# Two more weight places in layer two, and the last two experts' third matrices moved behind all others

## What was changed

Layer two gets two more places in `arena`, which grows by one place (8 KB in each partition), while the space for dynamic DMA descriptors is set to 8192. `hrow` now lies on `sg`, the sorting buffer `work` on the same place too, and the gate rows, the final gain and the squares' buffer move; the final gain is loaded by SyncE behind the last weight instead of by GpSimd ahead of the experts. The order of the last loads becomes gate 15, up 14, up 15, down 14, down 15 at the end (before: up 14, gate 15, down 14, up 15, down 15), and the products follow it. The sums of the last two experts go to all eight banks of `psum`: expert 14's are opened between the second and third unit of down 15, and expert 15's are added on them there. The last loads are issued in the order given by `expert_loads`, and the core of the diff is:

```diff
-    arena = sb("arena", [P, 25360])
+    arena = sb("arena", [P, 25360 + SLOT])
...
-    spare = [area(MOE1 + 1536, D), area(MOE1, D)]
+    last_onehot = area(MOE1 + 1536, NX * P)
+    last_yg = area(MOE1 + 512, 512)
+    END_BANKS = [(1, 3), (5, 7), (0, 4), (6, 2)]
...
-    hrow = [area(BIG + 13056, F), area(MOE1 + 3072, 512)]
-    yg = [area(BIG + 14080, D), area(MOE1 + 3584, 512)]
-    work = [area(BIG + 16384, 2 * P), area(MOE1 + 4096, 2 * P)]
-    g2row = [area(BIG + 16640, D), area(MOE1 + 4352, 512)]
-    fgain = area(BIG + 16384, D)
+    hrow = [area(BIG + 13056, F), sg[1]]
+    yg = [area(BIG + 14080, D), area(MOE1 + 3072, 512)]
+    work = [area(BIG + 16384, 2 * P), area(MOE1 + 2560, 2 * P)]
+    g2row = [area(BIG + 16640, D), area(MOE1 + 3840, 512)]
...
-    EXTRA = [LATE, [BIG + 10240, BIG + 12288, BIG + 14336] + LATE[0:4]]
-    EARLY = [0, 3]
+    EXTRA = [LATE, [BIG + 11536 + SLOT * n for n in range(4)] + LATE[0:4] + [BIG + 9488]]
+    EARLY = [0, 4]
...
+    def expert_loads(l, e):
+
+        if l == DEPTH - 1 and e >= NE - 2:
+            return [(1, e), (0, e + 1), (1, e + 1)] if e == NE - 2 else [(2, e - 1), (2, e)]
+        return ([(0, 0)] if e == 0 else []) + [(1, e)] + ([(0, e + 1)] if e < NE - 1 else []) + [(2, e)]
...
+                    if l == DEPTH - 1 and m == TURN[l] - 1:
+                        for j in range(2):
+                            sp.wait_ge(*LS[l](f"stn{j}", 16 * len(range(j, nq(l), 2))))
...
+        sp.wait_ge(free, spent(where[("exp", DEPTH - 1)]) + FGAIN_UNIT + 1)
+        sp.dma_start(fgain, norm_final.rearrange("(a n) -> a n", a=1).broadcast_to([P, D])).then_inc(s_nf, 16)
...
-                product(e, DOWN, 6, latent_mid, context_mid)
+                if not last or e < NE - 2:
+                    product(e, DOWN, 6, latent_mid, context_mid)
             e = NE - 1
-            product(e, UP, 4, latent_in(1), context_in(1), (lambda e: to_tokens(e - 1, 0)) if last else None)
             if last:
-                to_tokens(e - 1, 1)
-            turn_gated(e)
+                product(e - 1, DOWN, 4, latent_in(1), context_in(1))
+                turn_gated(e)
+                product(e, UP, 6, latent_mid, context_mid)
...
-                product(e, DOWN_LAST, 6, latent_mid, context_mid)
-                to_tokens(e, 0)
-                to_tokens(e, 1)
...
+                def one_before(e):
+
+                    pe.wait_ge(*L("yg", e))
+                    pe.wait_ge(*L("ad", 2 * (e - 1)))
+                    for blk in range(NX):
+                        for h in range(2):
+                            if END_BANKS[blk][h] != 2:
+                                end_sum(blk, h, yg[l], onehot, True, False)
+
+                product(e, DOWN_LAST, 2, last_in, context_mid, one_before)
+                pe.wait_ge(*L("yg", e + 1))
+                for blk in range(NX):
+                    for h in range(2):
+                        if END_BANKS[blk][h] == 2:
+                            end_sum(blk, h, yg[l], onehot, True, False)
+                        ins = end_sum(blk, h, last_yg, last_onehot, False, True)
+                    if blk % 2:
+                        ins.then_inc(L["sa"], 1)
                 continue
...
             if last:
-                summed(e - 1, 0)
-            gated(e, unit_no(l, e, UP + 4))
-            if last:
-                summed(e - 1, 1)
-            hidden_out(e)
+                gated(e, unit_no(l, e - 1, DOWN + 4))
+                hidden_out(e, last_mid)
+                rows_out(e - 1, unit_no(l, e, UP + 4))
...
-    nc = bacc.Bacc("TRN2", target_bir_lowering=False, num_devices=1)
+    nc = bacc.Bacc("TRN2", target_bir_lowering=False, num_devices=1, dynamic_dma_scratch_size=8192)
```

More of the change, by code:

```diff
@@ L177, in build_program @@
     xs = [[area(BIG + 5120 + 8 * CAP * n, 8, CAP) for n in range(2)], [area(MOE1 + 8 * CAPX * n, 8, CAPX) for n in range(2)]]
+    last_mid = area(MOE1, 4, P)
     hTs = [area(BIG + 5120 + 16 * CAP, 6, P), area(MOE1 + 16 * CAPX, 4, P)]
     LATE = [SLOT * n for n in range(6)]
-    EXTRA = [LATE, [BIG + 10240, BIG + 12288, BIG + 14336] + LATE[0:4]]
-    EARLY = [0, 3]
+    EXTRA = [LATE, [BIG + 11536 + SLOT * n for n in range(4)] + LATE[0:4] + [BIG + 9488]]
+    EARLY = [0, 4]
     assert DEPTH == 2
@@ L302, in long_place @@
         return arena[:, at:at + SLOT], extra_landed[x], 16 * (turn + 1 + loads)
+    spare = [long_place(DEPTH - 1, UNITS_E * (NE - 2) + 9 + n)[0][:, 0:D] for n in range(2)]
+    FGAIN_UNIT = UNITS_E * (NE - 2) + 8
+    fgain = long_place(DEPTH - 1, FGAIN_UNIT)[0][:, 0:D]
     def spent(n):
@@ L358, in build_program @@
     last_lat = sem("last_latents_down")
-    last_yg = sem("last_latents_gated")
+    lat_yg = sem("last_latents_gated")
     ahead_mm = sem("ahead_rows_summed")
@@ L568, in row_n, with sums_at @@
         return h_n[t % 2] if l == DEPTH - 1 else o_n[t % 2]
-    def sums_at(part, blk, h, e=None):
-        return (0, 2, 4, 6)[2 * (blk % 2) + h] if part and e == NE - 1 else 1 + 4 * (blk % 2) + 2 * h
+    def sums_at(blk, h):
+        return 1 + 4 * (blk % 2) + 2 * h
     def rows_landed(l, t):
@@ L698, in _ @@
             for e in range(NE):
-                for which, expert in ([(0, 0)] if e == 0 else []) + [(1, e)] + (
-                        [(0, e + 1)] if e < NE - 1 else []) + [(2, e)]:
+                for which, expert in expert_loads(l, e):
                     load_long(which, expert, m)
@@ L812, in _ @@
             if l == DEPTH - 1:
-                pool.wait_ge(*L("x1", nq(l)))
-                pool.dma_start(fgain, norm_final.rearrange("(a n) -> a n", a=1).broadcast_to([P, D])
-                               ).then_inc(s_nf, 16)
                 pool.wait_ge(*L("lg", nq(l)))
@@ L1072, in _ @@
                 act.wait_ge(*L("stn0", 16 * len(range(0, nq(l), 2))))
+                act.wait_ge(*L("stn1", 16 * len(range(1, nq(l), 2))))
             act.activation(g2row[l][:, 0:n_col], psum[:, 0:n_col], ACT.Copy).then_inc(L["g2e"], 1)
@@ L1508, in latent_mid, with last_in @@
                 return hTs[l][:, k % 4, 64 * (k // 4):64 * (k // 4) + 64]
+            def last_in(k):
+                return last_mid[:, k % 4, 64 * (k // 4):64 * (k // 4) + 64]
             def context_mid(k):
@@ L1563, in to_tokens @@
                 pe.wait_ge(*L("yg", e + 1))
-                if part == 0 or e < NE - 1:
-                    pe.wait_ge(*L("ad", 2 * e + part))
+                pe.wait_ge(*L("ad", 2 * e + part))
                 for blk in (2 * part, 2 * part + 1):
@@ L1568, in to_tokens @@
                         half = slice(64 * h, 64 * h + 64)
-                        ins = mm(bank(sums_at(part, blk, h, e)), onehot[half, blk * P:(blk + 1) * P], yg[l][half, 0:512],
+                        ins = mm(bank(sums_at(blk, h)), onehot[half, blk * P:(blk + 1) * P], yg[l][half, 0:512],
                                  start=True, stop=True)
@@ L1584, in _, with end_sum @@
                 pe.wait_ge(*L("hs", e + 1))
-                product(e, DOWN, 6, latent_mid, context_mid)
+                if not last or e < NE - 2:
+                    product(e, DOWN, 6, latent_mid, context_mid)
             e = NE - 1
-            product(e, UP, 4, latent_in(1), context_in(1), (lambda e: to_tokens(e - 1, 0)) if last else None)
             if last:
-                to_tokens(e - 1, 1)
-            turn_gated(e)
+                product(e - 1, DOWN, 4, latent_in(1), context_in(1))
+                turn_gated(e)
+                product(e, UP, 6, latent_mid, context_mid)
+            else:
+                product(e, UP, 4, latent_in(1), context_in(1))
+                turn_gated(e)
             pe.wait_ge(*L("hs", e + 1))
             if last:
-                product(e, DOWN_LAST, 6, latent_mid, context_mid)
-                to_tokens(e, 0)
-                to_tokens(e, 1)
+                def end_sum(blk, h, rows, ones, start, stop):
+                    half = slice(64 * h, 64 * h + 64)
+                    return mm(bank(END_BANKS[blk][h]), ones[half, blk * P:(blk + 1) * P], rows[half, 0:512],
+                              start=start, stop=stop)
+                def one_before(e):
[14 more added lines that the diff above has]
+                        ins.then_inc(L["sa"], 1)
                 continue
@@ L1602, in rows_ahead @@
                     return
-                pe.wait_ge(last_yg, 1)
+                pe.wait_ge(lat_yg, 1)
                 for h in range(2):
@@ L1920, in lists_in @@
                 dve.wait_ge(*L("aT", g + 1))
-                if last:
-                    dve.wait_ge(*L("stn0", 16 * len(range(0, nq(l), 2))))
                 ins = dve.tensor_copy(work[l][rows, 0:2 * P], psum[rows, LISTS_AT:LISTS_AT + 2 * P])
@@ L2051, in gated, with hidden_out @@
                 tt(hrow[l][:, 0:n_col], psum[:, 2048:2048 + n_col], sg[l][:, 0:n_col], ALU.mult).then_inc(L["he"], 1)
-            def hidden_out(e):
+            def hidden_out(e, to=hTs[l]):
```

(36 more changed lines are left out.)

## The program it belongs to

```python
def _ec_moe(h, router, w_gate, w_up, w_down):
    B, n, _ = h.shape
    cap = CAPACITY_FACTOR * n // N_EXPERTS
    aff = jax.nn.softmax((h @ router).astype(jnp.float32), axis=-1)
    g, idx = lax.top_k(jnp.swapaxes(aff, 1, 2), cap)
    bidx = jnp.arange(B)[:, None, None]
    xs = h[bidx, idx]
    a = jnp.einsum('becd,edf->becf', xs, w_gate)
    u = jnp.einsum('becd,edf->becf', xs, w_up)
    y = jnp.einsum('becf,efd->becd', jax.nn.silu(a) * u, w_down) * g[..., None].astype(h.dtype)
    return jnp.zeros_like(h).at[bidx, idx].add(y)
...
        x = x + g2 * _ec_moe(hx2, router[l], w_gate[l], w_up[l], w_down[l])
...
    return _rmsnorm(x, norm_final)
```

## Where the time went without the edit

| what | before |
|---|---|
| measured time, median of 3 | 1926.44 us |
| profiled execution's own time | 1923.94 us |
| span of its profile | 1922.1 us |
| PE busy | 1776.2 us, 92% of the span |
| DVE busy | 788.4 us, 41% |
| ACT busy | 370.2 us, 19% |
| POOL busy | 232.5 us, 12% |
| queue 1 (weights) | 476.17 MB, 61.6% of 16 engines' span |

### Profiler output for the unedited kernel

The page is one execution under the profiler, slowest core; times in us unless marked ns, Lnnn a source line. Parts: engine busy times, 40 slices in busy tenths (PEclk is TensorE's granted clock), DMA queues, the critical chain, the costliest instruction groups (busy, mean ns, idle before and its releaser), DMA issues.

```text
span 1922.1 us, 31140 instructions
## 1 busy us (share of the span) xinstructions
PE 1776.2 (92%) x13332; PEld 923.5 (48%) x13332; DVE 788.4 (41%) x1631; ACT 370.2 (19%) x806; POOL 232.5 (12%) x316
## 2 busy tenths in 40 slices
PE   6999999999799999999998999999949999888896
PEld 3886467854344444444443876577423332222221
DVE  2895666647621111111112674765242332323233
ACT  3212445623200000000001313555210000000001
POOL 1000331001011212111111001410000000000000
PEclk9999998999799999999999999999969999999998
DMA  9543000076789999999997833001579999999995
GB/s 386 218 156 153 1 1 1 2 295 231 271 319 393 398 393 399 394 395 392 397 394 284 343 136 132 1 23 45 219 273 395 405 408 412 405 413 403 411 415 230
DMA packets 83074, 525.69 MB, mean 274 GB/s; under 512 B 11280, under 2 KB 13600, under 8 KB 24064
## 3 DMA queue, kind: packets, MB, share of 16 engines
q1 hardware_dynamic: 65952, 476.17, 61.6%
q0 software_dynamic: 14784, 47.33, 7.9%
q10 hardware_dynamic: 2208, 0.26, 0.1%
HBM read 506.94 MB, written 16.79 MB: 272 GB/s over the span
## 4 chain that ended last, share of the span: by engine, by line
PE 74%; DMA 17%; DVE 5%; ACT 3%; issue 1%; SPq 0%; POOL 0%; DVEq 0%; POOLq 0%; ACTq 0%
PE psum L1487 16%; PE psum L1481 9%; PE psum L1490 8%; DMA ring<-in_w_up 7%; PE psum L1199 6%; DMA arena<-in_w_up 6%; PE psum L1163 6%; PE psum L1372 5%; PE psum L1275 5%; PE psum L1322 3%; PE psum L1293 3%; PE psum L1249 2%; PE psum L1569 2%; ACT arena L1009 2%; PE psum L1233 1%
## 5 line engine op out<-in xcount | busy, mean ns | idle before, releaser
L1487 PE MATMUL psum<-ring,arena 128*32 128x512 f32 x1920 | 250.4, 593 | 0.0
L1481 PE MATMUL psum<-ring,arena 128*64 128x512 f32 x976 | 228.6, 603 | 23.1 <-DMA ring<-in_w_down 12.9
L1084 ACT ACTIVATE arena<-psum 128x768 f32<-128x768 f32 (+1 forms) x32 | 22.5, 704 | 909.7 <-PE psum L1490 462.2
L1490 PE MATMUL psum<-ring,arena 128*32 128x256 f32 x1920 | 147.5, 379 | 0.0
L1481 PE MATMUL psum<-arena 128*64 128x512 f32 x560 | 132.3, 607 | 15.5 <-DMA arena<-in_w_down 6.6
L1481 PEld LDWEIGHTS psum<-ring,arena 128*64 128x64 f32 x976 | 63.9, 137 | 168.7 <-issue 117.2
L1372 PE MATMUL psum<-ring,arena 128*128 128x512 f32 x320 | 142.6, 597 | 0.0
L1009 ACT ACTIVATE arena<-psum,smx 128x768 f32<-128x768 f32 (+4 forms) x160 | 118.9, 748 | 107.6 <-DVE smx L1807 107.3
L1807 DVE TENSOR_REDUCE smx<-psum 128x1 f32<-128x768 f32 (+4 forms) x160 | 115.9, 766 | 38.9 <-PE psum L1233 27.8
L1490 PEld LDWEIGHTS psum<-ring,arena 128*32 128x32 f32 x1920 | 62.4, 110 | 143.6 <-issue 143.6
L1487 PE MATMUL psum<-arena 128*32 128x512 f32 x960 | 125.2, 593 | 0.0
(11 more groups left out here) (290 smaller groups left out, 2072.1 us busy)
## 6 DMA issues: line engine op xcount, KB each, us to landing
ring<-in_w_gate SPq DMA_DIRECT2D x88, 1024.0 KB, 28.4
ring<-in_w_up SPq DMA_DIRECT2D x84, 1024.0 KB, 27.9
ring<-in_w_down SPq DMA_DIRECT2D x82, 1024.0 KB, 28.4
arena<-in_w_down SPq DMA_DIRECT2D x46, 1024.0 KB, 28.1
arena<-in_w_up SPq DMA_DIRECT2D x44, 1024.0 KB, 28.3
arena<-in_w_gate SPq DMA_DIRECT2D x40, 1024.0 KB, 28.4
ring<-in_w_adat SPq DMA_DIRECT2D x32, 1024.0 KB, 6.3
ring<-in_w_in SPq DMA_DIRECT2D x18, 1024.0 KB, 18.6
```

The costliest lines, as they stand in the source:

```text
L1481: ins = mm(psum[64 * n:64 * n + 64, b * 512:(b + 1) * 512], lhs(k), w[:, n * 512:(n + 1) * 512], start=k == 0, stop=k == KD - 1)
L1487: ins = mm(psum[r0:r0 + 32, b * 512:(b + 1) * 512], lhs(k)[:, 32 * g:32 * g + 32], w[:, n * 512:(n + 1) * 512], start=k == 0, stop=k == KD ...
L1490: ins = mm(psum[32 * j:32 * j + 32, (b + 1) * 512:(b + 1) * 512 + 256], lhs_c(k), w[:, j * 256:(j + 1) * 256], start=k == 0, stop=k == KD - 1)
```

## Forecast, written ahead of the run

The prediction took layer two's expert weights to bound the kernel twice, at the pause and through the work behind the last weight. Its terms, 5.3 + 4.9 - 1.3 = 8.9 us gained, gave 1917.5 us, between 1914.0 and 1922.0.

## Timing with the edit

Change in run time: -0.31%.

| what | before | after |
|---|---|---|
| median | 1929.11 us (17 runs) | 1922.05 us (17 runs) |
| lowest, highest | 1923.15, 1931.51 us | 1916.22, 1926.46 us |
| ratio to before | 1 | 0.9969, 95% interval 0.9959 to 0.9978 |
| span of the profile | 1922.1 us | 1917.9 us |

By the ratio the change gains 0.31%, 6.0 us (0.0031 x 1929.11; the interval gives 4.2 to 7.9 us). The ratio is not the quotient of the medians, which lie 7.1 us apart; gains are told by the ratio, as it comes with an interval. Runs of one kernel spread over 8 to 10 us in this table, so single spans say little, and stages are compared by differences inside one trace.

A forecast was written before the change was run, and what follows sets the result against it.

The forecast's parts named there:

- the work behind the last weight: Layer two's end: new order cuts work behind the last weight from 8.9 to 4.0 us, a gain of 4.9 us.
- the charge for the gather: First gather in layer two, 3.91 us: two added transfers run beside it until about 1432, costing 1.3 us.
- two more units fetched in the pause: Pause in layer two's weight queue: two more places fetch two more units, so the last weight lands 5.3 us earlier.
- the halved space for dynamic descriptors: GpSimd's layer-one gathers and scatters wait, half a microsecond or more per expert in both layers: about 1931 us; slower 0.05.

## Review

### Why the prediction was wrong in size and right in direction

The prediction was 1917.5 us, a gain of 8.9 us, with 1922.0 as its upper end. Measured were 1922.05 us and a gain of 6.0 us (ratio 0.9969, interval 0.9959 to 0.9978). In these rounds the kernel before took 1929.11 us and not the 1926.44 us from which the prediction subtracted, and that 2.7 us stands in the difference of the two times as well: 6.0 us off 1926.44 would have been 1920.4, inside the range. Of the gain itself all three terms were mis-sized, by far the most the one for the work behind the last weight, and it was luck that the charge for the gather, which was not due, took half of that error back.

**The main cause, two more units fetched in the pause: right, and a little too large.** The prediction said that the weight queue, idle until the first expert's product frees a place, would use the pause for two more of the 192 units, and that the last weight would land 5.3 us earlier. The kernel before has 19 places for weights and the changed one 21. The two places alone (with the buffers, descriptor space and final gain's load moved for them, and the old order at the end) brought the ratio 0.9968 (0.9954 to 0.9983), which is the measured gain within its uncertainty; two places fewer than before, 17, and nothing else changed, cost 4.4 us (ratio 1.0023, 1.0010 to 1.0035). The changed kernel put back to 19 places gained 1.7 us (between a loss of 0.6 and a gain of 3.9), so neither the new order nor what was moved for the places brings the main part. From the queue's restart to its last issue, three profiles with 19 places show 433.7 to 434.5 us and three with 21 show 428.9 to 429.8: on average 4.6 us less. The 5.3 came from dividing the whole stretch up to the end of the DMA by the units issued in it, which gave 2.64 us for one and puts the last unit's way from issue to landing into the quotient. The issues themselves follow at (1871.1 - 1439.5)/172 = 2.51 us, with 172 intervals from the first issue behind the pause to the last, so 5.0 us for two; what is left to 4.6 is within the spread of the three profiles. The Trainium skill, page "DMA: Bandwidth & Descriptors", section "Where 436 GB/s comes from", puts the ceiling of the ports that a core's 16 engines load through at 435 GB/s, and the limit for one core's loads from HBM at about 358. The trace of before shows 402 to 420 GB/s at a share of 1.01 between 1450 and 1880 us: below the first and above the second, where the measurement decides. With the engines that busy, fewer bytes behind the restart were what could shorten the stretch.

**The work behind the last weight: the step that failed.** The prediction had the last weight land at 1895.8, with 8.9 us of work behind it, and took the new order to cut that to 4.0, a gain of 4.9 us. It read a DMA share of 0.16 in the slice of 1895 to 1900 as full activity for 0.8 us. By single microseconds the share falls from 0.88 at 1893 to 0.04 at 1897, and the last weight, issued at about 1871.1, lands 27.0 us later, at about 1898.1. So 6.6 us of work lay behind it and not 8.9. In the new order the last one lands at about 1896.7 (24.85 us behind the end of the last issue, as where it could be read) and the product ends at 1900.9, 4.2 us behind: the 4.0 was nearly right, and the gain is 2.4 us. The changed kernel with the old 19 places gained 1.7 us (ratio 0.9991, 0.9980 to 1.0003), and 4.9 lie outside its interval. Why 4.2 are left was seen by leaving out the sums of the expert before the last, which stand in the last product: TensorE then waited for every unit, and its product ended 2.2 us earlier, 2.0 us behind the last landing. The Trainium skill, page "DMA: Bandwidth & Descriptors", section "Why a DMA increments its semaphore by 16 and not by 1", says that a DMA runs on up to 16 engines that finish independently, and that only the full count means that all data has landed. The thinning share over five microseconds is in line with that.

**A part of that gain is the clock's.** Behind its wait of 2.60 us the last product of before ran its first half at a granted clock of 0.50, which is 1.2 GHz, and took 8.8 us in both profiles of that kernel. With 17 and with 21 places, in the same order and behind the same wait, it ran at full clock (2.4 GHz) and took 7.1 us. At full clock the old order leaves 29.8 us behind the last issue, the new one 29.1: on top of the two places the new order brings only 0.7 us, with the low clock 2.3 us. So part of what the two places alone measured is the clock too: in their trace 4.3 us less to the last issue and 1.7 us less behind it than in the first of before, and with the new order added the ratio stayed the same (0.9968, then 0.9969). Why the clock fell in the one pair of profiles and not in the other stays open. The new order has no such wait and ran at full clock in all three of its profiles.

**The charge for the first gather: did not come.** The prediction took off 1.3 us because the added transfers would run beside the first gather of token rows, from 1429.47 to about 1432. They did end at about 1432, but the gather of that trace started only at 1431.62, so they met for some 0.4 us. In the other two profiles with 21 places the DMA share also fell to 0.06 or less in the microsecond behind the one in which the gather started. The gather took 3.91, 3.81 and 4.00 us with 21 places and 3.91 to 3.94 us with 17 or 19. Nor was the restart of the queue late: 50.8 to 51.2 us behind its ninth issue with 21 places, 51.1 us in three of the four profiles with fewer, and 50.0 us only in the first profile of before. What a full overlap would cost was not measured.

**The way to slower that was named, the halved space for dynamic descriptors, was not seen.** In layer one's experts, at 600 to 1000 us, both traces show TensorE busy for 100.00 us of every 100 us and a DMA share of 1.02. The space was not changed by itself in any run. (The price named for it, half a microsecond for each of 32 experts, would be 16 us on top of 1917.5 and end at 1933.5, not at about 1931.)

Summed by the traces: 4.6 us to the last issue, 2.3 us behind it against the low clock (0.7 against the full one), and 0.3 us between the last gating and the end, which the prediction left out: 7.2 us or 5.6. The measured 4.2 to 7.9 us hold both.

### What to carry to other kernels

Where the stretch behind a pause is bound by transfers, as here, a place that fills in the pause is worth about the spacing of the issues: 2.5 us here, with 2.3 measured for each from 19 to 21 places and 3.2 from 17 to 19. It is seen at once as a difference from restart to last issue. When work behind the last transfer is priced, take the landing from the issue of that transfer plus its time to landing, or from single microseconds: a share over a coarse slice at the end of a stream dates it too early. Compare kernels by stretches within one trace when runs spread more than the change.

### What was not expected of the hardware

The start of a stage varies more than the change is worth: the ninth unit of layer two was issued at 1389.57 to 1394.91 in seven profiles, over parts of the program whose instructions the change hardly touches.

The same wait of 2.60 us ahead of the last product was followed by a product of 8.81 us in both profiles with 19 places, and of 7.11 us with 17 and 21. Whether the granted clock falls there seems to depend on when the wait comes; two profiles on each side do not settle it. The Trainium skill, page "TensorE: Matmul & The Clock Gate", section "Part 1: The HAM clock gate", says that the monitor behind the clock is free-running, so that the moment of a change depends on where the work falls in it. That would fit both outcomes, but no run here shows it.

Transfers of 1 MB issued near the end took 26 to 28 us to land while issues followed every 2.5 us on average (before, eight from 1853.41 to about 1871.1), so some ten were on their way at once. And all four kernels with the new layout spent 17.0 to 17.1 us from the last gating to the end, the three profiles with the old one 17.3 to 17.4. The chain from the last gating to the start of the last scaling is the same 12.7 us in before and after, and that scaling takes 1.28 us in both, so the 0.3 us lie in the store or behind it; their cause stays open.
